# A decoder step on eight cores: bias strips loaded without a table, a later cache branch, column sums by a ones product

## The chip, the cores and the metric

One Trainium2 chip, all eight of its cores, one launch. Every core runs the same program on its own data; nothing is exchanged between cores. The metric is the device time of the slowest core, in microseconds; lower is better. TensorE multiplies, VectorE and ScalarE work element by element, GpSimd does so too and issues transfers, SyncE only issues transfers.

## What is computed

One layer of a hybrid decoder for 2048 prompt tokens and, for each of eight samples, 8 new tokens on a cache of 2048. Every core takes 256 prompt tokens (every second one of a window of 512) and one sample.

```python
h = x @ w_in                                  # q, k, v, gate of A; q, f, i, gate of B
# A: 8 heads of 64; (window, dilation) = (128,1), (512,4), (2048,16)
out, lse = attend(q, keys at distances 0, d, 2d, ..., window, T5 bias)   # per pair
attn = combine_by_denominator(outs, lses)
# B: HGRN2, 4 heads, state 128 x 128: S_t = diag(f_t) S_{t-1} + (1-f_t) i_t^T, o_t = S_t^T q_t
mix = concat(attn * silu(ga), rmsnorm(o_b) * norm_g * silu(gb))
z = ALPHA * x + mix @ w_out
y = (z - mean(z)) * rsqrt(var(z) + EPS) * ln_g + ln_b       # over the 1024 channels
```

The outputs are y, the updated key and value windows, and the states.

## The kernel before, in words

Activations lie with channels on partitions. Products with weights are done in three passes of fp32r parts (high x high, high x low, low x high): each piece of x or of a weight lands in one of three `raw` buffers (five at the start), ScalarE rounds it (the high part), VectorE subtracts (the low part; GpSimd for some weights), and the buffer is then free for the next load. The order of all groups, and of the pieces after each group, is written by hand in `plan()`.

**Stream.** Windows 0 to 7 of 256 tokens are projected for branch B (groups F, I, with own-token groups O between), then keys and values of branch A (groups K, V). SyncE issues one load per piece in `pieces` order (L1778). From the first piece of window 6 on it first waits for `repeated`, and then issues three `build_table` transfers ahead of every piece (L1711, L1714, L1719), 96 in all.

**The bias.** The 32 buckets are expanded on TensorE into one vector per head (`bias_rows`, kept in `fdv`), written to DRAM (`vec`, L1631), repeated 32 times there as `rep` (L1633) and 8 times as `rep_s` (L1634) by GpSimd's queue. `build_table` reads `rep` with a row pitch that shifts each row by its token's distance and writes `tab` in DRAM, [head, block, 128 tokens, 768 columns]; `load_bias(g)` (L1724) brings two heads' rows into `bias`, and `mask_bias(g)` on GpSimd adds the key mask (L1588 to L1591).

**Attention.** Eight units u = (g, B), two heads and one block of 128 tokens each. `scores(u)` makes 384 columns of dilation 1, 128 of dilation 16 and 256 of dilation 4 (L647, L652, L656); VectorE's `lowest` adds the bias and takes the minimum (L1329), ScalarE's `exponential` follows (L1024), TensorE turns the result (`turn`, L670, L673), VectorE and ScalarE copy it (`keep_turned_keys` L1336, `keep_quarter_keys` L1031), and `values(u)` multiplies (L689 to L703); `finish` (L1350, L1352) gates, `round_attention` (L1067) and `rest_of_attention` (L1358) split. Each engine runs a hand-written loop over u = 0 to 9. Into that loop are woven the sample's cache branch (`cache_scores` L719 to L722, `cache_lowest` L1378, which waits for the eight `sbias` transfers L1682, `cache_turn` L732, `cache_values` L743) and the output product of branch B: `project_b(j)` (L776), which VectorE adds to x in `keep_b(j)` (L1414).

**Output weights.** Eight pieces n in three `raw` buffers: SyncE loads (L1762), ScalarE rounds (`round_out_weights`, L1041), GpSimd subtracts (`rest_of_out_weights`, L1597). `project_b(0)` waits for the first four, `project_a(0)` (L793) for all.

**Tail.** After each `project_a(j)`, VectorE adds it to z (L1419), ScalarE squares (L1077), VectorE adds z and the square to `sums` (L1427). Then TensorE multiplies `sums` by a column of 1/1024 (L801), giving mean and mean square of 264 tokens as 88 x 3 each; VectorE and GpSimd make the inverse deviation (L1431 to L1437, the power -0.5 at L1697); TensorE spreads both over the partitions (L808); VectorE multiplies and adds in four pairs of tiles (L1444, L1446), ScalarE applies ln_g and ln_b (L1081), SyncE stores.

## Time and profile before

| | |
|---|---|
| median of 3 runs | 572.42 us (570.22 to 572.89) |
| profiled execution | 570.81 us, its span 569.0 us (core 2, the slowest) |
| spans of the cores | 560.2, 564.0, 569.0, 561.6, 558.6, 564.2, 560.3, 568.0 us |
| busy in the span | TensorE 503.5 us (88%), VectorE 219.5, ScalarE 171.1, GpSimd 106.8 |
| moved by DMA | 77.69 MB in 48256 packets |

The profile is one execution. Starts are counted from the first instruction of the slowest core. In a timeline row "idle before" is the engine's idle time just ahead of the row and what ended it. The granted clock is 1 at TensorE's 2.4 GHz and one half at 1.2 GHz; a mean lies between.

### The profile page before, as it was taken

The numbers are of one execution on the slowest core, as the hardware profiler recorded it, in microseconds if no ns is written. First come the engines' busy times: TensorE is split into PE (matmuls) and PEld (weight loads), VectorE is DVE, ScalarE is ACT, GpSimd is POOL, SyncE is SP. The second block draws the span as 40 slices with busy tenths as digits, with TensorE's granted clock in tenths as the row PEclk, the third lists the DMA queues.
The fourth block names the chain that finished last, engine by engine and source line by source line (L and its number), as shares of the span: only waits on it lengthen the run. The fifth ranks groups of instructions, "written<-read, shape, count | busy, mean of one in ns | idle before, by whom it ended". The sixth has DMA issues, their size and how long they took to land.

```text
span 569.0 us, 9982 instructions; the slowest of 8 cores (558.6 to 569.0 us)
## 1 busy us (share of the span) xinstructions
PE 503.5 (88%) x4214; PEld 439.5 (77%) x4214; DVE 219.5 (39%) x428; ACT 171.1 (30%) x337; POOL 106.8 (19%) x136
## 2 busy tenths in 40 slices
PE   2997999999999579999979999999999658959972
PEld 2986899987989569999779788998799326748971
DVE  2665426253441062323548552311101424554354
ACT  3543223231131032233432022301421514543223
POOL 1035230000031011110001000000207913542400
PEclk9999999999999979999988999999999978988995
DMA  6782661112139897678884030201859691862002
GB/s 163 205 273 92 162 170 56 41 71 74 56 76 162 170 207 202 143 200 220 225 211 138 38 85 20 94 2 38 313 203 287 152 255 48 260 193 76 1 1 76
DMA packets 48256, 77.69 MB, mean 137 GB/s; under 512 B 13950, under 2 KB 30094, under 8 KB 47828
## 3 DMA queue, kind: packets, MB, share of 16 engines
q1 hardware_dynamic: 43636, 61.77, 38.1%
q0 software_dynamic: 3472, 15.14, 11.2%
q8 instruction: 33, 0.54, 0.4%
q10 hardware_dynamic: 1104, 0.15, 0.2%
q14 instruction: 11, 0.09, 0.1%
HBM read 72.01 MB, written 22.24 MB: 166 GB/s over the span
## 4 chain that ended last, share of the span: by engine, by line
PE 61%; DMA 15%; issue 6%; DVE 5%; POOL 5%; ACT 4%; SPq 3%; ACTq 1%; DVEq 0%; POOLq 0%
PE banks L477 22%; PE banks L466 20%; DMA bias_rep_s<-bias_vec 4%; DMA raw<-in_w_o 2%; DMA sbias<-bias_rep_s 2%; PE banks L533 2%; PE banks L554 2%; PE banks L776 2%; PE banks L670 1%; PE banks L694 1%; DMA raw<-in_w_f 1%; PE banks L689 1%; DMA kmask<-in_kmask 1%; POOL wout L1597 1%; DMA raw<-in_w_k 1%
## 5 line engine op out<-in xcount | busy, mean ns | idle before, releaser
L466 PE MATMUL banks<-X,W 128*128 128x256 f32 (+2 forms) x1248 | 159.3, 288 | 11.9 <-DVE W L1175 11.9
L466 PEld LDWEIGHTS banks<-X,W 128*128 128x128 f32 x1248 | 155.7, 192 | 13.2 <-DVE W L1175 12.1
L477 PE MATMUL banks<-W,X 128*128 128x512 f32 (+1 forms) x648 | 156.7, 398 | 4.3 <-POOL W L1556 4.3
L477 PEld LDWEIGHTS banks<-W,X 128*128 128x128 f32 (+1 forms) x648 | 119.1, 187 | 34.6 <-POOL W L1556 5.6
L1175 DVE TENSOR_TENSOR X<-raw,X 128x512 fp32r<-128x512 f32 (+2 forms) x45 | 31.0, 705 | 136.9 <-ACT X L910 136.9
L466 PE MATMUL banks<-Xo,Wo 128*128 128x264 f32 x384 | 49.6, 285 | 0.0
L466 PEld LDWEIGHTS banks<-Xo,Wo 128*128 128x128 f32 x384 | 48.1, 188 | 1.9 <-issue 1.2
L910 ACT ACTIVATE X<-raw 128x512 fp32r<-128x512 f32 (+2 forms) x45 | 27.8, 638 | 42.1 <-DMA raw<-in_x_win 21.5
L1175 DVE TENSOR_TENSOR Wo<-raw,Wo 128x1024 fp32r<-128x1024 f32 x15 | 19.7, 1312 | 41.3 <-ACT Wo L910 41.3
L944 ACT ACTIVATE fdv<-banks 128x512 f32<-128x512 f32 x16 | 9.5, 596 | 62.9 <-PE banks L477 62.9
L1597 POOL TENSOR_TENSOR wout<-raw,wout 128x1024 fp32r<-128x1024 f32 x8 | 18.9, 2371 | 39.4 <-ACT wout L1041 39.4
L980 ACT ACTIVATE vst<-banks 128x512 f32<-128x512 f32 (+1 forms) x11 | 6.6, 597 | 55.0 <-PE banks L477 55.0
L1577 POOL DMA_DIRECT2D vrow<-vst x11 | 6.1, 557 | 88.5 <-ACT vst L980 88.5
L533 PE MATMUL banks<-fdv,khn 128*128 128x128 f32 x96 | 13.6, 302 | 10.0 <-ACT khn L988 10.0
L1175 DVE TENSOR_TENSOR W<-raw,W 128x1024 fp32r<-128x1024 f32 x12 | 14.7, 1227 | 17.5 <-ACT W L910 17.4
L533 PEld LDWEIGHTS banks<-fdv,khn 128*128 128x128 f32 x96 | 12.8, 215 | 10.6 <-ACT khn L988 10.2
L910 ACT ACTIVATE W<-raw 128x1024 fp32r<-128x1024 f32 x14 | 14.8, 1058 | 19.4 <-DMA raw<-in_w_k 7.0
L776 PE MATMUL banks<-mhi_b,wout 128*128 128x264 f32 x64 | 14.4, 311 | 6.3 <-POOL wout L1597 6.3
L1329 DVE CUSTOM_DVE_ANT_0 prob<-banks,bias 128x768 f32<-128x768 f32 x16 | 15.2, 953 | 11.4 <-PE banks L656 11.4
L931 ACT ACTIVATE fb<-banks 128x512 f32<-128x512 f32 x12 | 7.1, 594 | 40.6 <-PE banks L466 36.2
L1024 ACT ACTIVATE prob<-prob,low 128x768 f32<-128x768 f32 x16 | 15.0, 935 | 11.9 <-DVE low L1329 11.9
L1031 ACT ACTIVATE probT<-banks 128x256 f32<-128x256 f32 x16 | 6.1, 384 | 40.4 <-PE banks L673 40.4
(236 smaller groups left out, 616.5 us busy)
## 6 DMA issues: line engine op xcount, KB each, us to landing
raw<-in_w_o SPq DMA_DIRECT2D x15, 512.0 KB, 5.7
bias<-bias_tab SPq DMA_DIRECT2D x4, 1536.0 KB, 11.4
raw<-in_x_win SPq DMA_DIRECT2D x21, 256.0 KB, 3.3
raw<-in_x_kv SPq DMA_DIRECT2D x16, 256.0 KB, 3.0
raw<-in_w_out SPq DMA_DIRECT2D x8, 512.0 KB, 5.1
out_vwin_s<-in_cache_v POOLq DMA_DIRECT2D x8, 510.0 KB, 8.4
bias_tab<-bias_rep SPq DMA_DIRECT2D x16, 192.0 KB, 5.4
vrow<-vst POOLq DMA_DIRECT2D x10, 256.0 KB, 2.3
```

Source lines behind the costliest of these rows:

```text
L466: mm = pe.matmul(out, w[wp][:, k], X[:, xp, k, c0:c0 + n], start=(k == 0 and m == 0), stop=(k == KD - 1 and m == 2))
L477: mm = pe.matmul(out, X[:, xp, k, c0:c0 + m], rows_of(wp, k), start=(k == 0 and n == 0), stop=(k == KD - 1 and n == 2))
L533: mm = pe.matmul(banks[:, 5, c], khn[:, t, c], v[:, 2 * (s % 2) + t, c], start=(t == 0), stop=(t == 1))
L554: mm = pe.matmul(out[r, h, c // 2].rearrange("p (n j) -> p n j", j=w), q, keys, start=True, stop=True)
L776: mm = pe.matmul(out, wout[:, k, wp, j * P:(j + 1) * P], x[:, k - 4], start=(k == 4 and m == 0), stop=(k == KD - 1 and m == 2))
L910: nc.scalar.activation(hi, r, ACT.Copy).then_inc(hi_done, 1)
L931: nc.scalar.activation(dst, bank.rearrange("p (h t) -> p h t", h=2), ACT.Sigmoid).then_inc(evacuated, 1)
L944: nc.scalar.activation(v[:, 2 * (g[1] % 2) + g[2]], bank, ACT.Copy).then_inc(evacuated, 1)
L1024: nc.scalar.activation(prob[:, n % 4], prob[:, n % 4], ACT.Exp, bias=low[:, n:n + 1], scale=-1.0, accum_out=den[:, n:n + 1]).then_inc(e_do ...
L1175: tt(lo, r, hi.bitcast(F32), ALU.subtract).then_inc(split_done, 1)
L1329: nc.vector.tensor_tensor_reduce(prob[:, n % 4], banks[:, 2 + 2 * x:4 + 2 * x].rearrange("p a n -> p (a n)")[:, 0:UW], bias[:, g % 2, x, B ...
L1597: ptt(wout[:, k, 1], raw[:, n % RAW], wout[:, k, 0].bitcast(F32), ALU.subtract).then_inc(wo_lo, 1)
```

## The change

- **Bias.** `tab`, `build_table` and their 96 transfers are gone, and SyncE no longer waits for `repeated` ahead of window 6's pieces; it does so ahead of `load_bias(0)`. `rep` has 19 copies instead of 32 of a vector of 1102 instead of 1462 columns. `load_bias(g)` brings only block 1's strip, straight from `rep`, in 12 transfers of 64 rows. GpSimd makes block 0's strip from block 1's, shifted (16 columns for dilation 16, 64 for dilation 4), with the mask, and masks block 1's; the columns that block 0 never sees are set to NEG once. Dilation 4's key columns run by token, so `scores` reads them at a stride, and `v4` is loaded in 2 transfers instead of 4 with the rows in that order. The key mask has 768 columns instead of 512.
- **Order.** All of the cache branch is one unit later. `mask_bias(1)` stands behind the `sbias` transfers in GpSimd's queue. `project_b(0)` ends unit 7 (before: unit 6), two follow in unit 8, one in unit 9, four after the units; output weight roundings are one unit later.
- **Output weights.** VectorE subtracts the odd n, GpSimd the even.
- **Tail.** `ones` is 128 x 128, so that a product of it with `sums` gives mean and mean square of every token on all partitions at once. `sums` holds the first seven tiles, the last tile is added on TensorE. ScalarE squares the mean, VectorE subtracts, GpSimd takes the power -0.5 over 128 x 264 elements; VectorE subtracts the mean meanwhile and then multiplies.

```diff
-L4W = DIL4_KEYS + 31
-L4 = 7 * L4W
-L16 = PERCLS + 31
+L4 = 4 * DIL4_KEYS + 64
+L16 = PERCLS + 16
+COPIES = 19
...
-        zb_banks = (1, 1, 1, 1, 2, 3, 4, 5)
-        za_banks = (6, 7, 1, 2, 3, 4, 5, 6)
+        zb_banks = (1, 1, 2, 3, 4, 5, 1, 2)
+        za_banks = (6, 7, 3, 4, 5, 1, 2, 6)
+        MEAN, SQUARE = 7, 3
...
-                                           kodd[r, g].rearrange("p (c b) j -> p b c j", b=2)[:, b, :, PERCLS - DIL4_KEYS:],
+                                           kodd[r, g].rearrange("p (c b) j -> p b j c", b=2)[:, b, PERCLS - DIL4_KEYS:],
...
                 def project_b(j):
                     if j == 0:
-                        pe.wait_ge(wo_lo, NG)
+                        pe.wait_ge(wo_lo, NG // 2)
+                        pe.wait_ge(wo_lo_odd, NG // 2)
                         pe.wait_ge(blo_done, NBLK + 1)
                         pe.wait_ge(gs_done, 2)
-                    elif j < 4:
-                        pe.wait_ge(zb_kept, j)
-                    else:
+                    elif j == 1:
+                        pe.wait_ge(zb_kept, 1)
+                    elif j == 2:
                         pe.wait_ge(p_done, NH)
+                    elif j >= 6:
+                        pe.wait_ge(zb_kept, j - 4)
...
+                    pe.wait_ge(sum_done, 2 * (KD - 2))
                     pe.wait_ge(ones_set, 1)
...
+                    for n, bank in enumerate((MEAN, SQUARE)):
+                        pe.matmul(banks[:, bank, 0:OWN], ones[:], sums[:, n], start=True, stop=False)
+                    pe.wait_ge(z_kept, KD)
+                    pe.matmul(banks[:, MEAN, 0:OWN], ones[:], z[:, KD - 1], start=False, stop=True).then_inc(st_sum, 1)
+                    pe.wait_ge(sq_kept, KD)
+                    pe.matmul(banks[:, SQUARE, 0:OWN], ones[:], sq[:, (KD - 1) % 2], start=False, stop=True).then_inc(st_sum, 1)
...
+                act.wait_ge(st_sum, 1)
+                nc.scalar.activation(inv[:], banks[:, MEAN, 0:OWN], ACT.Square).then_inc(st_step, 1)
...
+                def rest_of_out_weights(n):
+                    k = OUT_ORDER[n]
+                    dve.wait_ge(wo_hi, n + 1)
+                    tt(wout[:, k, 1], raw[:, n % RAW], wout[:, k, 0].bitcast(F32), ALU.subtract).then_inc(wo_lo_odd, 1)
...
+                def spread_variance():
+                    dve.wait_ge(st_sum, 2)
                     dve.wait_ge(st_step, 1)
...
+                    stt(inv[:], banks[:, SQUARE, 0:OWN], EPS, inv[:], ALU.add, ALU.subtract).then_inc(st_step, 1)
...
+                def centre(n):
+                    js = slice(2 * n, 2 * n + 2)
+                    tt(z[:, js], z[:, js], banks[:, MEAN, 0:OWN].unsqueeze(1).to_broadcast([P, 2, OWN]), ALU.subtract).then_inc(zc_done, 1)
...
-                    tt(z[:, js], z[:, js], wide(0), ALU.mult).then_inc(zn_done, 1)
-                    dve.wait_ge(zn_done, 2 * n + 1)
-                    tt(z[:, js], z[:, js], wide(1), ALU.add).then_inc(zn_done, 1)
+                        dve.wait_ge(rstd_done, 1)
+                    dve.wait_ge(zc_done, n + 1)
+                    tt(z[:, js], z[:, js], inv[:].unsqueeze(1).to_broadcast([P, 2, OWN]), ALU.mult).then_inc(zn_done, 1)
...
-                    if u in (7, 8):
-                        keep_b(2 * u - 13)
+                    if u in (8, 9):
+                        keep_b(2 * u - 16)
...
+                    if 5 <= u <= 8:
+                        rest_of_out_weights(2 * u - 9)
...
-                    if 6 <= u <= 8:
-                        keep_b(2 * (u - 6))
+                    if u in (8, 9):
+                        keep_b(2 * u - 15)
...
+                    one, two = bias[:, u, :, 0], bias[:, u, :, 1]
+                    wide = lambda c0, n: kmask[:, c0:c0 + n].unsqueeze(1).to_broadcast([P, 2, n])
+                    ptt(one[:, :, 0:K1], two[:, :, 0:K1], wide(0, K1), ALU.add)
+                    ptt(one[:, :, C16:C16 + K16 - 16], two[:, :, C16 + 16:C16 + K16], wide(C16, K16 - 16), ALU.add)
+                    ptt(one[:, :, C4:C4 + K4 - 64], two[:, :, C4 + 64:C4 + K4], wide(C4, K4 - 64), ALU.add).then_inc(bias_moved, 1)
+                    pool.wait_ge(bias_moved, g + 1)
+                    ptt(two[:, :, C16:C16 + 96], two[:, :, C16:C16 + 96], wide(C16, 96), ALU.add)
+                    ptt(two[:, :, C4 + 64:C4 + 128], two[:, :, C4 + 64:C4 + 128], wide(C4 + 64, 64), ALU.add).then_inc(bias_ready, 1)
...
-                pool.wait_ge(st_step, 3)
-                ptt(inv[:, 0], inv[:, 1], half[0:ROWS, 0:3], ALU.pow).then_inc(rstd_done, 1)
+                pool.wait_ge(st_step, 2)
+                ptt(inv[:], inv[:], half[:, 0:1].to_broadcast([P, OWN]), ALU.pow).then_inc(rstd_done, 1)
...
+                    for b in range(2):
+                        rows = slice(64 * b, 64 * (b + 1))
+                        for c0, n, base, qc, qm in ((0, K1, 2 * P - 2 - 2 * b, 4, 16), (C16, K16, L1 + L4 + 15, 0, 1), (C4, K4, L1 + 63, 1, 4)):
+                            for x in range(2):
+                                src = bass.AP(tensor=rep.tensor, offset=(2 * g + x) * LT + base, ap=[[L - qc, 4], [L - qm, 16], [1, n]])
+                                sp.dma_start(bias[rows, u, x, 1, c0:c0 + n], src).then_inc(bias_landed[u], 16)
...
                     if n >= RAW:
-                        sp.wait_ge(wo_lo, n - RAW + 1)
+                        sp.wait_ge(wo_lo_odd if (n - RAW) % 2 else wo_lo, (n - RAW) // 2 + 1)
...
-                    if n >= piece_of[("xw", 6, 0)]:
-                        if tables[0] == 0:
-                            sp.wait_ge(repeated, 32)
-                        for t in range(tables[0], min(tables[0] + 3, 12 * 8)):
-                            build_table(t)
-                            tables[0] = t + 1
...
-                sp.wait_ge(tab_built, 16 * 12 * 8)
+                sp.wait_ge(repeated, 32)
```

## Rows read from the trace of the kernel before

**Rows 1.** Waits, TensorE's and SyncE's: engine line waited for, us, times, longest.
```profile
PE banks L533 <- ACT khn L988: 10.0, 1, 10.0
...
SPq L1711 <- DMA bias_rep_s<-bias_vec: 24.6, 1, 24.6
```

**Rows 2.** Timeline, 160 to 206 us: start, us, engine, line, what, count, idle before.
```profile
164.58 0.33 SPq L1778 DMA_DIRECT2D raw<-in_w_o  x1
...
189.47 3.08 PE L466 MATMUL banks<-Xo,Wo 128*128 128x264 f32 x24
...
193.18 0.64 SPq L1778 DMA_DIRECT2D raw<-in_x_win  x1
...
200.18 1.81 SPq L1719 DMA_DIRECT2D bias_tab<-bias_rep  x3
...
202.53 3.78 PE L533 MATMUL banks<-fdv,khn 128*128 128x128 f32 x16 [9.97 <-ACT khn L988]
```

**Rows 3.** Chain that ended last, 202 to 240 us: start, us, engine, line, count.
```profile
206.31 11.40 PE banks L477 x48
...
235.80 1.78 PE banks L533 x16
```

**Rows 4.** Timeline, 262 to 310 us, key and value weights, then the score levels.
```profile
262.56 0.59 SPq L1778 DMA_DIRECT2D raw<-in_w_k  x1
...
287.16 0.59 SPq L1778 DMA_DIRECT2D raw<-in_w_v  x1
...
296.62 1.98 PE L554 MATMUL banks<-kd,own_qb 128*64 128x64 f32 x32 [3.39 <-DVE kd L1245]
...
308.59 1.16 PE L554 MATMUL banks<-kd,qd 128*64 128x64 f32 x32
```

**Rows 5.** Timeline, 450 to 474 us, attention units 1 to 3.
```profile
450.73 0.38 PE L673 MATMUL banks<-ident,prob 128*128 128x128 f32 x2
...
464.20 0.69 DVE L1378 CUSTOM_DVE_ANT_1 sprob<-banks,sbias 128x512 f32<-128x512 f32 x1 [11.14 <-DMA sbias<-bias_rep_s]
...
464.95 1.93 PE L719 MATMUL banks<-klow,qb_s 128*32 128x512 f32 x8 [6.89 <-DVE smn L1378]
...
471.63 1.81 POOL L1588 TENSOR_TENSOR bias<-bias,kmask 128x768 f32<-128x768 f32 x1 [14.12 <-DMA bias<-bias_tab]
...
473.49 0.92 PE L647 MATMUL banks<-kden,qp 64*128 64x384 f32 x4
```

**Rows 6.** Timeline, 498 to 539 us, from unit 6's scores to project_a.
```profile
498.96 0.92 PE L647 MATMUL banks<-kden,qp 64*128 64x384 f32 x4
...
505.62 1.99 ACT L1041 ACTIVATE wout<-raw 128x1024 fp32r<-128x1024 f32 x2
...
511.44 0.59 PE L776 MATMUL banks<-mhi_b,wout 128*128 128x264 f32 x1 [6.34 <-POOL wout L1597]
...
538.89 0.39 PE L793 MATMUL banks<-mhi_a,wout 128*128 128x264 f32 x1 [0.15 <-POOL wout L1597]
```

**Rows 7.** Timeline, 550 to 569 us: last output product, last two ScalarE steps.
```profile
550.61 0.28 PE L793 MATMUL banks<-mhi_a,wout 128*128 128x264 f32 x1
...
565.30 1.10 ACT L1081 ACTIVATE z<-z,lnb,lng 128x264 f32<-128x264 f32 x2 [0.25 <-DVE z L1446]
```

**Rows 8.** Groups of the page's part 5: line, engine, out<-in, count, busy, mean ns.
```profile
L1175 DVE TENSOR_TENSOR Wo<-raw,Wo 128x1024 fp32r<-128x1024 f32 x15 | 19.7, 1312 | 41.3 <-ACT Wo L910 41.3
```

**Rows 9.** Stretches: busy time by engine, then granted clock, DMA share and GB/s.
```profile
460.00:470.00 10.00, 5.05 (x56) 3.38 (x58) 3.84 (x11) 2.06 (x4) 0.00 (x0) 0.64 0.80 251
```

**Rows 10.** Groups of GpSimd by line and shape: count, busy us, mean ns.
```profile
L1551 POOL TENSOR_TENSOR own_gb<-own_gb,sgm 128x264 f32<-128x264 f32 x4 | 3.8, 958 | 65.0 <-ACT own_gb L940 65.0
...
L1605 POOL TENSOR_TENSOR rs<-rs,half 128x8 f32<-128x8 f32 x1 | 1.7, 1683 | 0.1
...
L1697 POOL TENSOR_TENSOR inv<-inv,half 88x3 f32<-88x3 f32 x1 | 0.9, 892 | 16.9 <-DVE inv L1435 16.9
...
L1605 POOL TENSOR_TENSOR rs<-rs,half 128x1 f32<-128x1 f32 x1 | 0.6, 584 | 0.1
```

More of the change, by code:

```diff
@@ L33 @@
 OWN = NT + NOWN
-ROWS = OWN // 3
 HA, DA = 8, 64
@@ L79 @@
 UW = K1 + K16 + K4
+C16, C4 = K1, K1 + K16
 NP, NH = NG * NBLK, HA * NBLK
@@ L105, in shape_constants @@
         put(x, K1 - 1 - x, 1)
-    for r in range(7):
-        for y in range(L4W):
-            put(L1 + r * L4W + y, 4 * (DIL4_KEYS - 1 - y) - (r - 3), 4)
+    for y in range(L4):
+        put(L1 + y, 4 * DIL4_KEYS - 1 - y, 4)
     for y in range(L16):
@@ L151, in key_mask @@
     assert DENSE0 + 256 + 1 > before and not d16[96:].any()
-    return np.where(np.concatenate([d1, d16]), NEG, 0.0).astype(np.float32)[None]
+    d4 = 4 * np.arange(K4) + 1 + T - 4 * K4 < before
+    assert np.array_equal(4 * np.arange(K4) + 3 + T - 4 * K4 < before, d4) and not d4[128:].any()
+    return np.where(np.concatenate([d1, d16, d4]), NEG, 0.0).astype(np.float32)[None]
 def core_x(core, prompt, sample):
@@ L301, in build @@
         (X0, X1, Xo, Wo, fdv), (_, vst, kd3, qd, at, khn3), (
-            qp, qz, kmask, prob, probT, v4, vd, v16, bias, S0, khnS), (_, z, sums, sq, stats, inv), (_, expand_r) = overlay(
+            qp, qz, kmask, prob, probT, v4, vd, v16, bias, S0, khnS), (_, z, sums, sq, inv), (_, expand_r) = overlay(
             "left",
@@ L881, in _ @@
                         turn(2 * u - 1)
-                    if u == 1:
+                    if u == 2:
                         cache_scores(0)
-                    if u == 2:
+                    if u == 3:
                         cache_scores(2)
-                    if u == 3:
+                    if u == 4:
                         cache_turn(0)
-                    if u == 4:
+                    if u == 5:
                         cache_turn(2)
-                    if u == 5:
+                    if u == 6:
                         cache_outputs()
-                    if 6 <= u <= 8:
-                        project_b(2 * (u - 6))
-                for j in range(5, KD):
+                    if u in (7, 8):
+                        project_b(2 * (u - 7))
+                for j in range(4, KD):
                     project_b(j)
@@ L1535, in _ @@
                     keep_a(j)
-                    add_tile(j)
-                invert_variance()
+                    if j >= 2:
+                        add_tile(j - 1)
+                spread_variance()
+                for n in range(KD // 2):
+                    centre(n)
                 for n in range(KD // 2):
@@ L1664, in _ @@
                 ins.then_inc(qperm_done, 1)
+                pool.wait_ge(s3_done, NCK)
+                pool.wait_ge(o3_done, NCK)
+                for c0, c1 in ((C16 + K16 - 16, C16 + K16), (C4 + K4 - 64, C4 + K4)):
+                    nc.gpsimd.memset(bias[:, :, :, 0, c0:c1], NEG).then_inc(never_set, 1)
                 pool.wait_ge(mask_landed, 16)
@@ L1667, in _ @@
                 inverse_rms(NBLK, NBLK + 1, 1)
-                mask_bias(1)
                 pool.wait_ge(group_done, NGR)
@@ L1682, in _ @@
                     pool.dma_start(sbias[r:r + NT, :], src).then_inc(cb_landed, 16)
+                mask_bias(1)
                 pool.wait_ge(evacuated, NGR)
@@ L1738, in load_quarter_values @@
                         sp.wait_ge(group_done, NGR)
-                    rows = vrow[0:T, w].rearrange("(j t h b one) d -> j t h b one d", t=2, h=2, b=2, one=2)[PERCLS - DIL4_KEYS:]
-                    for h in range(2):
-                        for t in range(2):
-                            sp.dma_start(v4[h * DIL4_KEYS:(h + 1) * DIL4_KEYS, u, t], rows[:, t, h, :, 1]).then_inc(v4_landed[u], 16)
+                    rows = vrow[T - 4 * K4:T, w].rearrange("(i p b one) d -> p i b one d", i=2, b=2, one=2)
+                    for i in range(2):
+                        sp.dma_start(v4[:, u, i], rows[:, i, :, 1]).then_inc(v4_landed[u], 16)
                 def load_cache(early):
```

143 lines of the change are left out of this document (45 added, 98 removed).

## The prediction

> **What bounds the kernel now.** I read the waits first [rows 1]: TensorE, busy for 88% of the span, loses its longest stretch after the start, 10.0 us, to ScalarE's turned keys, and SyncE's queue stands 24.6 us before its first table transfer. The timeline then gives the places.
>
> First, SyncE waits for the replicated bias before it may issue window 6's loads; they leave at 193.2 us and TensorE, whose product ended at 192.55, goes on at 202.53 [rows 2]. The state product takes 3.78 us where it takes 1.78 later, and the next group starts at 206.31 [rows 2, 3]. Second, at 296.62 us TensorE has stood 3.39 us for VectorE's key product, and then runs slowly: 1.98 us for a score level that takes 1.16 later [rows 4]. Third, cache_scores(1) stands until 464.95 because sbias lands just before 464.20: 6.89 us [rows 5]. Fourth, project_b(0) stands 6.34 us, until 511.44, for GpSimd's second weight parts [rows 6]. After it all comes a tail in which the engines work one after another [rows 7]. So up to 539 us a gain is time taken from these four places, and behind it any microsecond on the chain counts.
>
> **The change, part by part.** All is in the trace's own clock, against its execution: 569.0 us of span, 570.81 us of time; the median of the three runs is 572.42, 1.6 above it.
>
> *The tables go.* 96 transfers of SyncE and the wait ahead of them leave the load stream; the wait for the replicas comes after the last load, long after they landed. Window 6's first load can leave when its buffer is free, right behind the load of 164.58, and nothing wants it before the step's first group has ended; TensorE works on until 192.55 [rows 2]. Without the stall the state product would have ended at 192.55 + 1.78 = 194.3, so the next group gains 206.31 - 194.3 = 12.0 us, and 0.2 for its slow start: **12.2 us** [rows 2, 3]. Its low end is 0, if the replication (1.46 MB, now 0.67 MB) alone had slowed the loads; I take the upper end, since SyncE's queue was simply standing [rows 1]. The second stall comes of the same stream: each load had three table transfers behind it, 1.81 us of issue [rows 2]. From the load at 262.56 to the one at 287.16 there are nine steps of 2.7 us [rows 4]; 0.5 us less of each brings the first value weights, in front of the key product on VectorE, some 5 us earlier, and the wait was 3.39. It goes, with the clock behind it (two levels at 1.98 for 1.16, less their overlap 1.4, and 1.0, an estimate by the same ratio, in the group that follows): 3.4 + 1.4 + 1.0 = **5.8 us**; low end 2.5 (half the stall, some clock).
>
> *The strips.* Loading g is now 12 transfers of 64 rows (0.79 MB, pieces of 512 to 1536 bytes) instead of one of 1.57 MB: about 7 us of SyncE's issue, at 0.6 each [rows 2]. For g 0 and 1 that lies under the last groups. Behind load_bias(2) and (3) in SyncE's queue stand the values and output weights; those wait for later events anyway. GpSimd's work per g is 1696 elements for 1664, 4.6 us with one more hand-over. mask_bias(1) now stands behind the eight sbias issues (4.3 us), which leave 2 us earlier: I get bias 1 ready at 455.4, 2 us after unit 2's scores, which costs turn(3) 0.65 us. Bias 2 was used from 471.63 [rows 5]; with half its bytes, and kwin_p's transfers later, I get 466, masked by 470, for scores that end at 469.2: 0.4 us. Bounds for this wait: 0 and 7 us (it lands as before). The scores' last product reads keys at a stride; the half-speed bound is 0.7 us a unit, 5 in all; I take 0, since nothing in the rows speaks for a slower read.
>
> *The cache a unit later.* TensorE is free at 451.1 in unit 1, when the turn of 450.73 has ended [rows 5]. A plain unit (scores, two turns, values) lasts 6.14 us: from the score at 498.96 to 505.10, where the wait of 6.34 begins [rows 6]. Cache scores at full clock cost about 0.97 (half of 1.93) [rows 5]. Unit 2 then runs 451.15 to 459.1 (6.14 + 0.97 + 0.65 + hand-over) and unit 3, with the other two, to 467.2. sbias has to land by 462; it leaves 2 us earlier and I expect 460. The stall is gone. Units 4 to 6 do what 3 to 5 did, 498.96 - 473.49 = 25.5 us [rows 5, 6], plus 0.4: unit 7 starts at 493.05.
>
> *Half of the weight remainders on VectorE.* n = 1, 3, 5, 7 cost 1.3 us each there [rows 8]. project_b(0) needs n 0 to 3; GpSimd has n = 2 at 497.3 and VectorE n = 3 at 497.2. It arrives at 493.05 + 6.14 + 1.05 = 500.3 (1.05: turn(13) behind VectorE, which n = 3 and gate_samples held): no wait. But project_b(1) now waits for keep_b(0), and keep_b(0) is queued on VectorE behind n = 5, which needs ScalarE's roundings 4 and 5. In unit 6 ScalarE came to its roundings at 505.62, 6.66 us after the score [rows 6]; here, 2.6 later, at 502.4, both done at 504.4; VectorE: n = 5 to 505.8, rest_of_samples, turned keys, keep_b(0) to 508.3. TensorE was ready at 503.0: **5.3 us of new wait**, and behind it the lower clock. The granted clock fell to a mean of 0.64 in the ten microseconds that hold the wait of 6.89 [rows 9], between 1 (2.4 GHz) and its half (1.2 GHz); after 3.39 us of idle time steps took 1.7 times as long [rows 4]; a product and a values step, 3.9 us at full clock with the turn after them, get 3.5 more. Bounds of this item 0 (the order on ScalarE is kinder) and 12. The rest (seven products, two values, one turn) is 15.9 us: project_a starts at 503.0 + 8.8 + 15.9 = 527.7, against 538.89 [rows 6]: **11.2 us** gained.
>
> *The tail.* From the end of the last output product (550.9) to the end of the span (569.0) it took 18.1 us [rows 7]. The one-column products, the small VectorE steps, pow on 3 elements and the spreading products leave, and half of normalise. New chain: last keep_a and two sums 1.4; four fp32 products of 264 columns, 0.46 each by 1.78 for eight of 128 columns [rows 3], 1.85; Square, subtraction and hand-overs 1.15; **pow on 128 x 264**; the first product with the inverse 0.75; eight ScalarE steps 4.3 (two took 1.10); store 2.6, as from 566.4 to 569.0 now [rows 7]. centre() lies under pow.
>
> The price of pow: 1 element per partition 0.584 us, 3 elements 0.892, 8 elements 1.683 [rows 10]. That is 0.154 and 0.158 us for each further element, with 0.43 fixed; 88 or 128 partitions make no difference. 264 elements: 0.43 + 264 x 0.157 = **41.9 us**. The other bound is an ordinary product of 264 elements on GpSimd, 0.96 us [rows 10]. I take 41.9: the three pows lie on one straight line, and none of them costs like a product. Nothing hides it: normalise needs its result, and only centre() is free to run. Tail: 1.4 + 1.85 + 1.15 + 41.9 + 0.75 + 4.3 + 2.6 = 53.95, so **35.8 us more**.
>
> The Trainium skill (GPSIMD Engine Reference, 3.1 Elementwise) counts about 2.6 cycles an element for a tensor_tensor, an estimate of some 0.6 us for 264; by that page the total would be near 536. The ordinary product of rows 10 agrees with that rule; the pows do not.
>
> **Sum:** 570.81 - 12.2 - 5.8 - 11.2 + 35.8 = 577.4, which I round to 577.5. Were the profiled execution's lead over the median (1.6) kept, the median would be 579; it is well inside the range.
>
> **Rivals.** (1) *Pow is cheap for long rows* (faster): GpSimd overlaps elements once a row is long, the cost falls to that of a product, and the sum is 577.4 - 40.9 = 536.5. It decides at the pow: below 0.13 us an element (36 us in all) the change is no loss. For: the extrapolation is 33-fold. Against: 1 to 3 and 3 to 8 elements show no bend. 0.12, with mixtures down to 560. (2) *keep_b(0) doesn't hold TensorE*: 577.4 - 8.8 = 568.6. Against: the order is in the code. 0.08. (3) *Bias 2 is late*: the twelve small transfers land as late as the old one, bias_ready 3 comes 7 us after the scores, with 2.5 of clock: 587. For: saturated DMA engines there. Against: half the bytes. 0.10. (4) *The change doesn't free the loads*: replicas and cache copies alone keep window 6 waiting: 577.4 + 12.2 = 589.6. Against: SyncE's queue was idle. 0.04. The forecast has 0.66, its own range 571 to 583.
>
> **Numbers.** The range 569 to 586 takes in the forecast, most of (2) and the lower part of (3), and leaves out (1), (4). About 0.5% (2.9 us) can be told from no change. Faster (under 569.6): (1), half of (2): 0.17. Within: the forecast's lower part and the rest of (2): 0.15. Slower: 0.68.
>
> **What would show it.** In the trace after: no wait of SyncE before window 6, TensorE without a gap near 192 and 294; cache_scores(1) without a wait; a wait of project_b for keep_b(0) behind VectorE's remainder of n = 5; GpSimd's pow at about 42 us with TensorE idle, the share of GpSimd in the chain at 7%. A pow of a few microseconds would make the forecast wrong by its own length; a gap left at 192 by 12.

## The result and the profile after

The changed kernel takes 590.61 us (median) where the kernel before takes 572.65 us in the same runs: ratio 1.0298, 95% interval 1.0221 to 1.0375. It is slower, as forecast, but by 17 to 18 us and not by 5; the time lies above the range. Some executions fall into a slower state that the kernel does not cause (one of the four here took 628.58 us): the medians take them in, and the ratios use only the undisturbed ones, so where the two disagree the ratio counts. The profiled execution took 591.63 us with a span of 589.8.

The page of the changed kernel, slowest core (core 4): busy times, TensorE and GpSimd in 40 slices, granted clock, DMA packets, and the chain that ended last by engine and by line.

```profile
PE 500.6 (85%) x4198; PEld 434.7 (74%) x4198; DVE 225.6 (38%) x427; ACT 170.5 (29%) x338; POOL 140.1 (24%) x130
...
PE   3988999999999999999998999999989497894000
...
POOL 1043220000031111100100000021880343103994
PEclk9999999999999999999998999999999699699555
...
DMA packets 37631, 67.49 MB, mean 114 GB/s; under 512 B 6502, under 2 KB 21622, under 8 KB 37204
...
PE 68%; POOL 9%; issue 6%; DVE 4%; DMA 4%; ACT 4%; SPq 3%; ACTq 1%; DVEq 0%; POOLq 0%
...
L1706 POOL TENSOR_TENSOR inv<-inv,half 128x264 f32<-128x264 f32 x1 | 42.5, 42493 | 23.2 <-DVE inv L1432 23.2
```

The last slices show the tail: GpSimd alone at work, TensorE at zero. "issue 6%" is time on the chain in which the profile shows no releaser. The waits of TensorE say where part of it lies (the first line, at the start of the kernel, stood there before the change too):

```profile
PE banks L466 <- DVE W L1170: 10.7, 2, 10.3
PE banks L670 <- issue: 8.7, 3, 6.8
PE banks L779 <- DVE z L1414: 4.8, 1, 4.8
```

L533's wait of 10.0 us [rows 1] is gone, and so are those for sbias [rows 5] and for the weight remainders [rows 6]. New are 6.8 us in front of a turn of probabilities (L670) and 4.8 us in front of project_b(1) (L779). Over the eight cores the first is 3.6 to 6.8 us on seven and absent on core 5; the second is 4.8 us on all.

The timeline of core 4 from SyncE's twelve transfers of bias 2 to the turn that waits for them:

```profile
433.58 18.43 SPq L1723 DMA_DIRECT2D bias<-bias_rep  x12
...
436.21 3.56 POOL L1694 DMA_DIRECT2D out_kwin_p<-kodd  x4
...
439.36 1.00 POOL L1697 DMA_DIRECT2D out_vwin_p<-vrow  x1
...
458.97 1.79 POOL L1592 TENSOR_TENSOR bias<-bias,kmask 128x768 f32<-128x768 f32 x1 [18.08 <-DMA bias<-bias_rep]
...
463.43 0.96 DVE L1324 CUSTOM_DVE_ANT_0 prob<-banks,bias 128x768 f32<-128x768 f32 x1 [9.97 <-POOL bias L1597]
...
465.10 1.09 PE L670 MATMUL banks<-ident,prob 128*128 128x128 f32 x4 [6.81 <-issue]
```

The issues take 18.43 us, beside stores that GpSimd issues from 436.21 on. Bias 2 is there at 458.97, ready at 463.4, and TensorE goes on at 465.10. The wait is written as "issue", since the profile has no releaser for L670 there, but a turn needs ScalarE's exponential, which ran from 464.43 to 465.37, behind the reduction of 463.43. The stretches (busy time of PE, PEld, DVE, ACT and POOL, clock, DMA share, GB/s) show the clock behind both new waits, and through the tail:

```profile
450.00:460.00 10.00, 8.30 (x170) 5.77 (x166) 2.40 (x12) 1.50 (x5) 1.03 (x1) 1.00 0.62 168
460.00:470.00 10.00, 2.91 (x12) 2.21 (x14) 3.79 (x9) 3.91 (x8) 3.32 (x5) 0.59 0.39 128
470.00:480.00 10.00, 9.04 (x131) 5.58 (x129) 4.18 (x10) 5.35 (x13) 6.75 (x6) 0.89 0.21 67
500.00:510.00 10.00, 6.31 (x64) 6.08 (x66) 3.63 (x5) 0.31 (x2) 1.51 (x1) 0.64 0.16 52
```

Three stages, slowest core against slowest core (core 2 before, core 4 after), forecast and measured. The first score starts at 442.2 before and at 423.8 after; from there to the start of the last output product it is 108.4 us and 111.9; from there to the end of the span 18.4 and 54.1.

| stage | forecast | measured |
|---|---|---|
| up to the first scores | -18.0 | -18.4 |
| attention and output products | -11.2 | +3.5 |
| tail | +35.8 | +35.7 |

So the whole miss is in the middle stage. It is not an oddity of core 4: the median of the eight cores is 106.5 us before and 106.1 after, no gain where 11.2 were forecast. The first row pairs two cores that differ: each core set against itself, its first score comes 9 to 21 us sooner, 20.5 on core 2. From one unit's scores to the next's, in us, medians over the cores, worked out from the starts of L647's products (the last column runs to project_a's first product):

```
unit                 0      1      2      3      4      5      6      7+
before             4.20   7.25  18.64   8.60   8.02   8.85  15.42  23.51
after              4.67   6.12   8.90   8.19  14.50   9.72   9.33  32.87
after, core 4      4.66   5.14  10.66   8.19  17.20   9.64   9.33  35.47
first_biases_only  4.66   5.88   8.71   8.20   9.10   9.55   9.33  33.00
late_own_bank      4.66   5.79   8.41   8.19   9.54   9.70  10.66  27.05
```

Unit 2 lost the sbias stall (9.7 us), unit 6 the wait for the remainders (6.1). Unit 4, the first with bias 2, takes 6.5 us more than before (9.2 on core 4), and the stretch from unit 7 on, with the wait in front of project_b(1), takes 9.4 more (it also holds output products that stood in unit 6 before). The last two rows are experiments.

### The profile page after: what moved, and what is told of

It is laid out like the page before. It is cut to its first block, busy times and chain, and to the rows that moved or that the text cites. A ratio compares the mean times of both kernels' runs of the same rounds, so it can differ in the third digit from the quotient of the medians.

```text
span 589.8 us, 9889 instructions; the slowest of 8 cores (577.0 to 589.8 us)
## 1 busy us (share of the span) xinstructions
PE 500.6 (85%) x4198; PEld 434.7 (74%) x4198; DVE 225.6 (38%) x427; ACT 170.5 (29%) x338; POOL 140.1 (24%) x130
## 4 chain that ended last, share of the span: by engine, by line
PE 68%; POOL 9%; issue 6%; DVE 4%; DMA 4%; ACT 4%; SPq 3%; ACTq 1%; DVEq 0%; POOLq 0%
PE banks L466 29%; PE banks L477 26%; POOL inv L1706 7%; SPq L1723 3%; PE banks L533 2%; PE banks L554 1%; DMA bias<-bias_rep 1%; DMA raw<-in_w_f 1%; DMA raw<-in_w_o 1%; POOL W L1559 1%; PE banks L522 1%; DVE prob L1324 1%; ACT wout L1037 1%; PE banks L656 1%; PE banks L647 1%
## 5 line engine op out<-in xcount | busy, mean ns | idle before, releaser
L1706 POOL TENSOR_TENSOR inv<-inv,half 128x264 f32<-128x264 f32 x1 | 42.5, 42493 | 23.2 <-DVE inv L1432 23.2
L906 ACT ACTIVATE X<-raw 128x512 fp32r<-128x512 f32 (+2 forms) x45 | 27.5, 636 | 15.5 <-DMA raw<-in_x_kv 15.5
L1324 DVE CUSTOM_DVE_ANT_0 prob<-banks,bias 128x768 f32<-128x768 f32 x16 | 15.1, 951 | 19.2 <-POOL bias L1597 10.0
L670 PEld LDWEIGHTS banks<-ident,prob 128*128 128x128 f32 x64 | 7.3, 150 | 17.6 <-issue 17.6
L1020 ACT ACTIVATE prob<-prob,low 128x768 f32<-128x768 f32 x16 | 14.9, 934 | 15.5 <-DVE low L1324 15.3
L670 PE MATMUL banks<-ident,prob 128*128 128x128 f32 x64 | 11.3, 303 | 9.5 <-issue 8.7
L1170 DVE TENSOR_TENSOR W<-raw,W 128x1024 fp32r<-128x1024 f32 x12 | 14.7, 1226 | 11.4 <-ACT W L906 11.3
L1602 POOL TENSOR_TENSOR wout<-raw,wout 128x1024 fp32r<-128x1024 f32 x4 | 9.5, 2372 | 39.3 <-ACT wout L1037 39.3
L779 PE MATMUL banks<-mhi_b,wout 128*128 128x264 f32 x64 | 14.2, 312 | 4.8 <-DVE z L1414 4.8
```

The costliest lines, as they stand in the source:

```text
L670: mm = pe.transpose(banks[:, 6, i * P:(i + 1) * P], prob[:, n % 4, i * P:(i + 1) * P], ident[:])
L779: mm = pe.matmul(out, wout[:, k, wp, j * P:(j + 1) * P], x[:, k - 4], start=(k == 4 and m == 0), stop=(k == KD - 1 and m == 2))
L906: nc.scalar.activation(hi, r, ACT.Copy).then_inc(hi_done, 1)
L1020: nc.scalar.activation(prob[:, n % 4], prob[:, n % 4], ACT.Exp, bias=low[:, n:n + 1], scale=-1.0, accum_out=den[:, n:n + 1]).then_inc(e_do ...
L1170: tt(lo, r, hi.bitcast(F32), ALU.subtract).then_inc(split_done, 1)
L1324: nc.vector.tensor_tensor_reduce(prob[:, n % 4], banks[:, 2 + 2 * x:4 + 2 * x].rearrange("p a n -> p (a n)")[:, 0:UW], bias[:, g % 2, x, B ...
```

## The experiments

Each ran beside the kernel before on its chip; the ratios are to that. All start from the changed kernel unless said otherwise.

**1. The old tail.** add_channels, invert_variance, spread_stats and normalise as in the kernel before, on top of the change:

```diff
-                ptt(inv[:], inv[:], half[:, 0:1].to_broadcast([P, OWN]), ALU.pow).then_inc(rstd_done, 1)
+                ptt(inv[:, 0], inv[:, 1], half[0:ROWS, 0:3], ALU.pow).then_inc(rstd_done, 1)
```

> The changed kernel with the tail of the kernel before: sums over channels with the sums as the weights, variance on 88 rows and 3 columns, the power on 88x3, and the spread by the small products against the identity. Nothing else is touched. Theory (the power of 128x264 took 42.49 us on the chain and the rest of the new tail is a little shorter): the tail costs 35.7 us less (last projection to end: 54.1 us after, 18.4 us before), so 590.6 - 35.7 = 554.9 us, faster than the kernel before by 3%. Rival (the wide power covers something that would end late anyway, such as stores or the last transfers): the gain is under 20 us, and the time stays over 570.

552.34 us, ratio 0.9682 (0.9642 to 0.9722): 38.3 us less by the medians, 35.2 by the ratios (1.0298 - 0.9682 = 0.0616 of 572). The forecast of 35.7 holds; the rest of the change is worth 3% by itself.

**2. A narrow power.** Is the price one of elements?

```diff
-                ptt(inv[:], inv[:], half[:, 0:1].to_broadcast([P, OWN]), ALU.pow).then_inc(rstd_done, 1)
+                ptt(inv[:, 0:66], inv[:, 0:66], half[:, 0:1].to_broadcast([P, 66]), ALU.pow).then_inc(rstd_done, 1)
```

> The changed kernel with the power taken over the first 66 columns only (the other 198 keep their variance, so three quarters of y aren't the reference's). Theory (the time goes by the elements of one partition, 0.157 to 0.161 us each with 0.43 fixed): 0.43 + 66 x 0.16 = 10.9 us instead of 42.5, so 31.6 us less in all, 559 us. Rival (a large part of the 42.5 us is fixed, from loading code, or from the broadcast operand): 20 us or more for the power.

556.52 us in two executions, ratio 0.9737 (0.9662 to 0.9812), 32 us less by the ratios where 31.6 were expected. The group of this power in its run:

```profile
L1706 POOL TENSOR_TENSOR inv<-inv,half 128x66 f32<-128x66 f32 x1 | 11.0, 10953 | 23.2 <-DVE inv L1432 23.2
```

10.95 us for 66 elements and 42.49 for 264 give (42.49 - 10.95) / 198 = 0.159 us for each further element and 0.44 fixed. The same line gives 0.60, 0.92 and 1.71 for the three short powers of [rows 10], which took 0.584, 0.892 and 1.683: no bend anywhere.

**3. The root elsewhere.** ScalarE takes the square root, VectorE the reciprocal, on the same 128x264:

```diff
+                act.wait_ge(st_step, 2)
+                nc.scalar.activation(inv[:], inv[:], ACT.Sqrt).then_inc(st_step, 1)
...
+                        dve.wait_ge(st_step, 3)
+                        nc.vector.reciprocal(inv[:], inv[:]).then_inc(rstd_done, 1)
                         dve.wait_ge(rstd_done, 1)
...
-                pool.wait_ge(st_step, 2)
-                ptt(inv[:], inv[:], half[:, 0:1].to_broadcast([P, OWN]), ALU.pow).then_inc(rstd_done, 1)
```

> The changed kernel with GpSimd's power of 128x264 replaced by ScalarE's square root and VectorE's reciprocal on the same 128x264. Nothing else is touched. Theory (the price is that of the power on GpSimd, the spread by one product is cheaper than the old one): power 42.5 us away; in its place a table load of ScalarE, a square root of 0.4 us like the squares on 128x264, a reciprocal between 0.4 and 1.7 us, and three handovers: 4 us at most. 590.6 - 38.5 to -40 = 551 to 552 us, ratio 0.962 to 0.965, 3 us better than the old tail. Rival (reciprocal and square root of 264 elements cost much more than a copy of the same size, several us each): 555 to 560.

551.27 us, ratio 0.9645 (0.9569 to 0.9721). The timeline of its tail on core 5 (start, duration):

```profile
533.56 1.28 ACT L1159 ACT_TABLE_LOAD   x1
533.65 0.43 DVE L1434 SCALAR_TENSOR_TENSOR inv<-banks,inv 128x264 f32<-128x264 f32 x1 [2.19 <-PE banks L809]
534.00 2.54 DVE L1438 TENSOR_TENSOR z<-z,banks 128x528 f32<-128x528 f32 x4
534.86 0.42 ACT L1159 ACTIVATE inv<-inv 128x264 f32<-128x264 f32 x1
536.45 1.79 DVE L1444 RECIPROCAL inv<-inv 128x264 f32<-128x264 f32 x1
```

From VectorE's variance to the normalised factor it is 4.6 us (533.65 to 538.24), with the subtractions of centre() inside, where GpSimd's power alone needed 42.5. So the spread by one product is no loss; the price of the tail lay in the engine that took the power. That the new tail is 3 us better than the old one, as expected here, isn't shown: 0.9645 and 0.9682 lie within each other's intervals.

**4. The late bias.** Two kernels ask what bias 2 costs: one leaves out the loads and additions of biases 2 and 3, the other moves the stores of the windows.

```diff
-                        dve.wait_ge(bias_ready, g + 1)
+                        dve.wait_ge(bias_ready, min(g + 1, 2))
...
-                mask_bias(2)
...
-                mask_bias(3)
...
-                load_bias(2)
...
-                load_bias(3)
```

> The changed kernel without the loads and the GpSimd additions of biases 2 and 3: the head pairs 2 and 3 use the biases of 0 and 1, so their attention isn't the reference's. Theory (bias 2 lands late on every core, its wait on TensorE is 3.6 to 6.8 us and the low clock behind it 2 to 3 us more; the additions also slow VectorE): 8 to 11 us less, 580 to 582 us, and the stretch from the first scores to the last projection falls from 108-112 us to 98-101. Rival (the wait is covered by VectorE's own backlog, or comes back at the next step): under 3 us less, 588 or more.

581.99 us, ratio 1.0152 (1.0103 to 1.0201), 8.6 us less by the medians and 8.4 by the ratios. The stage takes 98.5 to 105.4 us, unit 4 takes 9.10 instead of 14.50. So late bias 2, with the clock behind it, is 5.4 us for the median core and 8.1 for core 4.

```diff
                 mask_bias(1)
+                mask_bias(2)
                 pool.wait_ge(evacuated, NGR)
...
-                mask_bias(2)
                 rest_of_out_weights(0)
```

(between the last two lie the issues of the stores, which thus come behind mask_bias(2))

> The changed kernel with the window stores of keys and values (1 MB in packets mostly under 2 KB) issued by GpSimd behind the additions to bias 2, so not at the time when SyncE issues bias 2's twelve strips. Theory 1 (the strips are slow since the stores fill the 16 DMA engines: 90% busy from 433 to 444 us on core 4, issue 18.4 us for 12): issue falls to about 7.6 us as on core 5, bias 2 lands near 449 on every core, and 3 to 5 us go: about 586.5. Theory 2 (a strip is slow by itself, since its outermost dimension of 4 lets it use few engines: 95 GB/s at 22% of the 16 engines when nothing else moves): bias 2 still lands 15 us or more after its first issue, the time within 1.5 us of 590.6.

583.17 us, ratio 1.0209 (1.0174 to 1.0243): 7.4 us less by the medians, 5.1 by the ratios, where leaving the loads out gives 8.6 and 8.4. Unit 4 comes down to 9.47 us at the median, but unit 6 grows from 9.33 to 10.66. The slowest core's (core 2) rows:

```profile
430.84 11.47 SPq L1723 DMA_DIRECT2D bias<-bias_rep  x12
...
448.28 1.83 POOL L1592 TENSOR_TENSOR bias<-bias,kmask 128x768 f32<-128x768 f32 x1 [14.75 <-DMA bias<-bias_rep]
...
454.48 0.63 PE L670 MATMUL banks<-ident,prob 128*128 128x128 f32 x4 [0.85 <-issue]
```

From SyncE's first issue to GpSimd's first addition it is 20.6 us in the changed kernel and 15.9 here (medians over the cores); the first addition starts at 443.5 to 450.9 instead of 449.7 to 459.0, and TensorE's wait is at most 0.9 us. But theory 2 isn't beaten: even with the stores away, bias 2 takes 13.3 to 18.3 us from its first issue, and on the core where the changed kernel issued the twelve in 7.61 us (core 5) it still took 18.7.

**5. Strips over more engines.** The strips with classes taken one by one:

```diff
-                    pool.wait_ge(bias_landed[u], 16 * 12 * (g // 2 + 1))
+                    pool.wait_ge(bias_landed[u], 16 * (12 if g < 2 else 36))
...
-                            for x in range(2):
+                            for c in range(4 if g >= 2 else 0):
+                                r = slice(64 * b + 16 * c, 64 * b + 16 * (c + 1))
+                                src = bass.AP(tensor=rep.tensor, offset=2 * g * LT + base + c * (L - qc), ap=[[L - qm, 16], [LT, 2], [1, n]])
+                                sp.dma_start(bias[r, u, :, 1, c0:c0 + n], src).then_inc(bias_landed[u], 16)
+                            for x in range(2 if g < 2 else 0):
                                 src = bass.AP(tensor=rep.tensor, offset=(2 * g + x) * LT + base, ap=[[L - qc, 4], [L - qm, 16], [1, n]])
                                 sp.dma_start(bias[rows, u, x, 1, c0:c0 + n], src).then_inc(bias_landed[u], 16)
```

> The changed kernel; biases 2 and 3 are loaded in 24 transfers of 16 rows and both heads each (outermost dimension 16) in place of 12 of 64 rows and one head (outermost dimension 4). The stores stay where the change has them. Theory 1 (in the changed kernel the strips come late since they share the DMA engines with GpSimd's stores): more issues in the same crowd, 24 at 0.6 us or more are 14.4 us at least, bias 2 lands at 450 to 459 us as before, and the time stays within 2 us of 590.6 (ratio 1.026 to 1.034). Theory 2 (an outermost dimension of 4 keeps a strip on few of the 16 DMA engines; 95 GB/s at 22% of the engines with nothing else under way): over 16 engines each lands sooner, and bias 2 lands by 449 us on every core, 4 to 6 us less, 585 to 586 us.

584.52 us, ratio 1.0222 (1.0156 to 1.0288): 6.1 us less by the medians, 4.3 by the ratios, whose intervals overlap; the traces tell more than the time. With the stores where they were, the 24 issues take an even 14.1 to 15.5 us on every core, where 12 took 7.6 to 18.4, and bias 2 is there at 446.5 to 450.4 us instead of 449.7 to 459.0. First a stretch of late_stores on core 1, in which nothing but bias 2's strips of 64 rows moves, then one of this kernel on core 4 while it issues bias 2, among the stores (busy times, clock, DMA share, GB/s):

```profile
434.00:442.00 8.00, 8.00 (x136) 4.45 (x131) 4.91 (x13) 3.14 (x8) 0.00 (x0) 1.00 0.28 90
```

```profile
433.00:446.00 13.00, 13.00 (x248) 8.15 (x246) 8.64 (x27) 5.12 (x12) 3.13 (x5) 1.00 0.85 173
```

The strips of 64 rows keep the equivalent of 0.28 x 16 = 4.5 DMA engines busy and move 90 GB/s: 0.79 MB need 8.7 us by that rate alone. (The share adds up packet times and is rough: it reads 1.05 for core 4 of the changed kernel from 433 to 444 us.) The Trainium skill (DMA: Bandwidth & Descriptors, "Why a DMA increments its semaphore by 16 and not by 1") says that a transfer is spread over the largest number up to 16 that divides the outermost dimension of both sides; by that rule a source of [4, 16, n] goes to 4 engines, and one of [16, 2, n] to 16. The trace agrees, with 4.5 engines in the one case and the earlier landing in the other. So both theories hold, and each names half: the strips are slow with few engines at work on them, and later still when the stores move beside them. Which engines carried the stores isn't shown.

**6. The order of the keys.** Alone, and on top of late_stores:

```diff
-                                           kodd[r, g].rearrange("p (c b) j -> p b j c", b=2)[:, b, PERCLS - DIL4_KEYS:],
+                                           kodd[r, g].rearrange("p (c b) j -> p b c j", b=2)[:, b, :, PERCLS - DIL4_KEYS:],
```

> The changed kernel, but the product of dilation 4 reads its keys class by class in runs of 64 as before, not one by one at a stride of 256. The scores then stand in another order than their biases and values: the attention of dilation 4 isn't the reference's, the counts and sizes of all instructions are. Theory (the strided stream costs 1.15 us for 8 products instead of 0.66, and TensorE is the bound there): 0.5 us in each of 8 units, 4.0 us in all: 586.6 us. Rival (the time goes into waits for VectorE and the bias that come next): the products take 0.66 us again, the whole stays within 1 us of 590.6.

> late_stores with dilation 4's keys read class by class in runs of 64 (so its scores stand in another order than their biases: the attention of dilation 4 isn't the reference's). In the changed kernel alone this order took the product from 1.15 to 0.66 us for 8, and yet the time fell by 1.5 us only against its own runs of before (ratio 1.0271 for 1.0298), with longer waits in front of L670. Theory (the units' 0.5 us each were there, but bias 2 came at the same time as before and took them back): with bias 2 early they count, 0.5 x 8 = 4 us: 583.2 - 4 = 579 us, ratio 1.014. Rival (the units are set by VectorE, whose work per unit is the same): within 1.5 us of late_stores, ratio 1.018 to 1.023.

586.78 us (ratio 1.0271, 1.0234 to 1.0308) and 580.78 (1.0164, 1.0112 to 1.0217). The row of the kernel before (core 2), then that of the changed kernel (core 4):

```profile
474.93 0.66 PE L656 MATMUL banks<-kodd,qp 64*64 64x256 f32 x8
...
480.74 1.15 PE L656 MATMUL banks<-kodd,qp 64*64 64x256 f32 x8
```

Read class by class the product takes 0.66 again, and the units that wait for nothing shrink by 0.47 to 0.51: 4.66 to 4.19 (unit 0), 8.20 to 7.69 (unit 3), 9.33 to 8.85 (unit 6, first kernel). But in the first kernel unit 4 grows from 14.50 to 17.05: TensorE comes 2 us sooner and waits that longer for bias 2. In the second, unit 4 takes 10.37 where late_stores has 9.47: TensorE waits 0.6 to 1.6 us for the turn behind bias 2 on five cores, where it waits 0.8 or 0.9 on two. Of 4 us in TensorE's work 2.6 (0.0045 of 571) reach the end by the ratios, whose intervals overlap; from the first score to the last output product the median core gains 0.3. So the price in TensorE's work is real, and whether any of it reaches the end isn't shown.

**7. A bank of its own for project_b(1)**, on top of late_stores:

```diff
-        zb_banks = (1, 1, 2, 3, 4, 5, 1, 2)
-        za_banks = (6, 7, 3, 4, 5, 1, 2, 6)
+        zb_banks = (1, 2, 3, 4, 5, 1, 2, 3)
+        za_banks = (6, 7, 4, 5, 1, 2, 3, 6)
...
                     elif j == 1:
-                        pe.wait_ge(zb_kept, 1)
-                    elif j == 2:
                         pe.wait_ge(p_done, NH)
-                    elif j >= 6:
+                    elif j >= 5:
                         pe.wait_ge(zb_kept, j - 4)
```

> late_stores with another order of the PSUM banks of the output projections: project_b(1) writes bank 2 and not bank 1, so it doesn't wait for keep_b(0); the later ones move on by one bank, and none of them comes to a bank sooner than its copy allows. Theory (TensorE stands 4.8 us before project_b(1) on every core, and the clock is low behind it): 4.8 us of the wait and 1.5 to 2.5 us of the clock go, 583.2 - 7 = 576 to 577 us, ratio 1.008 to 1.011. Rival (the same VectorE, busy with the remainder beside GpSimd's, is late for the next turn of the last probabilities as well, so that wait takes its place): at most 2 us go, 581 or more.

575.82 us, ratio 1.0080 (1.0053 to 1.0107): 7.4 us less than late_stores, and the last stretch takes 27.05 us instead of 33.17. No wait of L777, which is L779 of the changed kernel, is left in its list, though VectorE comes as late as before to keep_b(0). Why it is late, from the changed kernel on core 4: three remainders of VectorE, of the same shape, and GpSimd's beside the last two.

```profile
481.12 1.23 DVE L1362 TENSOR_TENSOR wout<-raw,wout 128x1024 fp32r<-128x1024 f32 x1 [0.66 <-ACT wout L1037]
...
490.24 2.38 POOL L1602 TENSOR_TENSOR wout<-raw,wout 128x1024 fp32r<-128x1024 f32 x1 [11.83 <-ACT wout L1037]
...
491.18 2.52 DVE L1362 TENSOR_TENSOR wout<-raw,wout 128x1024 fp32r<-128x1024 f32 x1 [1.64 <-ACT wout L1037]
...
499.17 2.34 POOL L1602 TENSOR_TENSOR wout<-raw,wout 128x1024 fp32r<-128x1024 f32 x1 [6.55 <-ACT wout L1037]
...
500.07 2.52 DVE L1362 TENSOR_TENSOR wout<-raw,wout 128x1024 fp32r<-128x1024 f32 x1 [1.60 <-ACT wout L1037]
...
503.69 0.59 PE L779 MATMUL banks<-mhi_b,wout 128*128 128x264 f32 x1 [4.81 <-DVE z L1414]
```

Alone it takes 1.23 us; begun while GpSimd's runs, 2.52, and it ends 1.1 us after GpSimd's. The Trainium skill (SBUF — State Buffer, "Who interferes with whom") states that a VectorE instruction with two SBUF inputs contends with a GpSimd instruction that reads SBUF, that the port pair they share is an exclusive lock, and that the order of issue decides which of the two blocks. The trace agrees, with VectorE as the one that comes second: 490.24 + 2.38 = 492.62, and with its own 1.23 us from there VectorE's would end at 493.85; it ends at 493.70.

**8. The first gap, in the kernel before.** The tables and the wait for the replicas start six loads later; nothing else:

```diff
-                    if n >= piece_of[("xw", 6, 0)]:
+                    if n >= piece_of[("xw", 7, 0)]:
```

> The kernel before with SyncE's table work (the wait for the repeated rows and the first tables) started six pieces later, at the first piece of the eighth x window; three tables a piece still fit before the last piece. All else stays. Theory (the wait for the repeated rows in front of the seventh window's pieces is what leaves TensorE without input at 192 us, 10.0 us on the slowest core, 6.3 on others, with the low clock behind it): the next pieces are issued ahead of the wait, the gap goes, and 8 to 11 us with it: 561 to 564 us, ratio 0.981 to 0.986. Rival (the gap is moved, not removed: the pieces behind the wait are late at their new place just as much): under 3 us, 569 or more.

561.70 us, ratio 0.9828 (0.9804 to 0.9852): 10.3 us less. TensorE's waits between 150 and 420 us in this kernel, core 2:

```profile
PE banks L554 <- DVE kd L1245: 6.1, 1, 6.1
PE banks L533 <- ACT khn L988: 2.0, 1, 2.0
```

The 10.0 us of [rows 1] are 2.0, and the gap of 6.3 to 10.6 us is gone on the seven other cores. No wait for the replicas is left in SyncE's queue on any core: before its first table transfer it waits, until 199.1 us on core 2, for a buffer that VectorE empties. The second wait stays, with three tables behind each load there as before: 6.1 us for 3.39 on core 2, 2.6 to 6.9 over the cores for 2.0 to 4.3. In the changed kernel, which has no tables, neither is left. So the first gap is shown to come of the wait for the replicas ahead of window 6; for the second, only its going with the tables is seen. One line of the kernel before was worth 1.7%.

**9. All repairs together**, late_stores, the bank and the root, and then the strips by class as well:

> The three repairs together on the changed kernel: GpSimd's window stores behind the additions to bias 2, project_b(1) in a bank of its own, and the power of 128x264 replaced by ScalarE's square root and VectorE's reciprocal. All of the computation is there. Theory (the costs lie one behind another on the path): 590.6 - 7.4 (late_stores) - 7.4 (the bank: 583.2 to 575.8) - 39.3 (the root: 590.6 to 551.3) = 536.5 us, ratio 0.939. Rival (a shorter attention brings out something that the long power hid, such as the last stores or w_out's transfers): over 541 us, ratio 0.947 or more.

> late_bank_sqrt with biases 2 and 3 in 24 transfers of 16 rows and both heads, as in strips_by_class. Theory (in late_bank_sqrt TensorE's wait for bias 2 is 0.8 us at most, so nothing is left to gain, and twice the issues, 14.7 us instead of 9, can cost): within 1 us of 537.5. Rival (the two repairs of bias 2 add up): 533 to 535 us.

537.52 us, ratio 0.9400 (0.9368 to 0.9433), and 537.03, ratio 0.9407 (0.9367 to 0.9448). The first beats the kernel before by 34 us and the changed one by 51 (ratios) to 53 (medians); its parts add up (536.5 expected). The strips by class bring nothing more: TensorE waits at most 0.8 us for the bias without them, and with the stores away bias 2's first addition comes 15.1 us behind the first issue for 15.3, since the 24 issues take 13.0 to 14.2 us themselves.

## Why the prediction was wrong

**The sum up to the attention** (12.2 + 5.8): 18.0 forecast, 18.4 measured between the slowest cores; tables_later shows the cause of the larger part by itself. That the forecast fits so closely is in part luck of the pair: core 2, whose rows it used, gained 20.5. Over the cores it was 9 to 21 us, as their gap at 192 us had been 6.3 to 10.6.

**The tail**: 35.8 forecast, 35.7 measured; the power 41.9 forecast, 42.49 measured. Rival 1 is out: a line through 1, 3 and 8 elements held to 264. The prediction's remark that the ordinary product of [rows 10] agrees with the rule of the Trainium skill (GPSIMD Engine Reference, 3.1 Elementwise) is loose: it took 0.96 us where the prediction's estimate from that rule is 0.6. Its 1.46 MB for the old replicas should be 1.50 (1462 x 8 x 32 x 4 bytes); nothing hangs on it.

**Bias 2 in "The strips"** is the step that failed: its wait stood in the sum with 0.4 us and cost 8.1 us on core 4, and leaving out the late loads takes 8.4 us off the whole. "I get 466, masked by 470, for scores that end at 469.2: 0.4 us" stands in the clock of the trace before. Less the 18.4 us by which core 4's first score is earlier than that of the trace before (423.8 for 442.2), it says landed at 447.6 and ready at 451.6. On core 4 bias 2 landed at 458.97 and was ready at 463.4, for scores that end at 455.1. The error sits in two numbers of the step: "about 7 us of SyncE's issue, at 0.6 each" was 11.6 to 18.4 on seven of the cores, and "half its bytes" was taken for less time, where strips alone keep only 28% of the DMA engines' time busy. "kwin_p's transfers later" helped nothing: before they were issued 1.8 us behind the one load of bias 2 (452.81 and 451.06 on core 2), now 2.6 us behind the first of twelve strips whose issue lasted 18.4 us, so into the midst of them. The rows of core 2 before:

```profile
451.06 0.38 SPq L1724 DMA_DIRECT2D bias<-bias_tab  x1
...
452.81 3.59 POOL L1685 DMA_DIRECT2D out_kwin_p<-kodd  x4
```

Rival 3, given 0.10, is what happened on seven of the eight cores: first issue to first addition was 20.6 us for the one load of 1.57 MB on core 2 before and 20.6 at the median for the twelve strips of half its bytes. Its 7 + 2.5 us is close to the 8.1 that bias 2 cost core 4 (17.20 - 9.10).

**The stride**: "I take 0, since nothing in the rows speaks for a slower read". The product took 1.15 for 0.66 us, 0.47 in each unit, 3.8 in all, inside the bound of 5 that the text had; how much of it reaches the end is open, as said in experiment 6. That no row shows a slow read was taken for a sign of a fast one; between bounds of 0 and 0.7 a unit no row spoke for either end.

**The rest of the stage.** On core 4 the attention took 111.9 us for 97.2 forecast, 14.7 more. By the pieces of the forecast: units 0 and 1 9.8 for 8.92; unit 2 10.66 for 7.95; unit 3 8.19 for 8.1; units 4 to 6 36.2 for 25.9; from unit 7 to project_a 35.5 for 34.65; the last products 11.6 for 11.7. In unit 2 a split of the cache scores (1.35 us of "issue" on this core, at most 0.3 on others) and the 0.5 of the stride are seen; what held it isn't known.

**keep_b(0)** was right in place, cause and size: 4.8 us for 5.3 on every core, and 7.4 with the clock behind it for 8.8. Part of that is luck: that VectorE and GpSimd stand in each other's way there, 1.3 us, wasn't forecast, and the steps from there to the end of keep_b(0), booked at 2.5 us, took 1.0 (502.59 to 503.63).

**sbias and project_b(0)** waited no more, as forecast, and mask_bias(1) was ready at 436.3 (455.4 less 18.4 is 437.0).

Left open: what the wait of 4.8 us would be with the remainders moved away from GpSimd's, and unit 2's extra time (2.7 us on core 4, 0.95 at the median, of which 0.5 is the stride).

## What to carry to other kernels

In these runs a transfer had three prices: its bytes, the number of issues, and how many engines were at work on it; one that replaces a big load by small strips must be costed in all three, against what other queues send in the same microseconds. A load that waits for a buffer leaves at a fixed point of its stage, so what decides is what the other queues issue at that same point. And a function of few distinct values, like this power, should run on few elements or on an engine that has it cheap: spreading first and computing after made 128 x 264 of what were 264 numbers.

## What the hardware showed beyond the forecast

- GpSimd's power: 0.159 us for each element of a partition from 1 to 264 elements (0.584, 0.892, 1.683, 10.95, 42.49 us for 1, 3, 8, 66, 264); an ordinary product of 264 took 0.96. VectorE's reciprocal of 264 elements took 1.79, four times the variance step on as many (0.43).
- An fp32 product whose 256 streamed keys stand at a wide stride: 1.15 us for eight, 0.66 with runs of 64.
- Strips with an outermost dimension of 4: 90 GB/s at 28% of the DMA engines' time.
- A tensor_tensor of VectorE on 128x1024 begun during one of GpSimd: 2.52 us for 1.23.
